# Expert loads around the first row gathers: two before them, ten behind them, in a two-layer encoder step

## The chip, the cores and the metric

The kernel runs on one core of one Trainium2 chip. The metric is device microseconds for one execution, the median of several runs. A profile is one further execution, recorded by the hardware.

## What is computed

Two layers of a streaming encoder, for 512 prompt frames and 32 frames of a running stream, 544 rows of 1024 values in float32. A layer is a token mixer and a mixture of experts, each with a residual:

```python
x = x + mix(rmsnorm(x, g_mix_norm))          # three parallel mixers, gates, out projection w_out
xn = rmsnorm(x, g_ffn_norm)
grp = argmax(xn @ w_router_group + b)        # one of 4 groups
top_v, top_i = top_k(expert_logits[grp], 2)  # two of the group's 4 experts
for e in range(16):
    h = silu(xn @ w_exp_gate[e]) * (xn @ w_exp_up[e])    # 1024 -> 256
    out += combine[:, e] * (h @ w_exp_down[e])           # 256 -> 1024
x = x + out
```

The change touches the passage from the out projection to the experts, in both layers.

## The kernel before

The kernel is written for the engines one by one: each has its own program, and semaphores order them (`wait_ge` waits, `then_inc` counts up). SP (SyncE) only issues DMAs, in the order of its program; what waits in it holds up everything behind it.

**Out projection and norm.** The 544 rows lie in five token tiles, four of 128 rows and one of 32, taken in the order `MID` = 4, 0, 1, 2, 3. TensorE multiplies each tile by the second half of `w_out` (lines L1418 to L1420; the semaphore `wo_mm` counts the tiles), VectorE adds the residual, ScalarE makes the norm's factor, and VectorE writes the scaled rows to `xrow` (L2322, counted by `fn_x`). Each tile's rows are then stored to `xrow_d` in DRAM (L789, SP; counted by `spill`, which also counts a store of the residual).

**Routing.** From the logits VectorE makes, expert by expert, one-hot tables and from these the numbers of the rows (`row_of`, L2840), which GpSimd needs for its gathers. TensorE does small products for it (L1532) with filler products between them (`busy`, L949; each `busy` product is two matmul rows in the profile), whose results nobody reads.

**Experts.** Each of the 16 experts has 96 places, so 12 tiles of 128 places hold three tiles for four experts. For tile j GpSimd gathers the 128 rows from `xrow_d` into one of two buffers (L901, `gather`), TensorE turns them (L1542, `turn_rows`), ScalarE and VectorE copy them out, TensorE multiplies by gate and up (L1554, `gate_up_tile`), the activation is made and turned (L1562), and TensorE multiplies by down (L1578, `down_tile`). ScalarE stores the results by DMA (L2190, 512 KB a tile). In TensorE's order the gate-up of tile j stands ahead of the down of tile j - 1. The buffer of a gather is free when the tile two before is turned.

**Weights.** An expert is 3 MB: gate, up and down, 1 MB each, loaded by SP (`load_gate_up` L618, `load_down` L623). There are six slots. The first six experts get them in order, a later one gets the slot of an earlier one, and SP issues its gate and up when the last gate-up that reads the slot is done (`gu_mm`), its down when the last down is done (`dn_mm`). The tile behind which an expert's slot is free is `freed_by(e)`:

```python
SLOT = [0, 1, 2, 4, 3, 5, 0, 1, 2, 4, 3, 1, 5, 4, 3, 0]
AT_HAND = 6
COL_TILES = [[(0, 0, 32), (0, 32, 32), (0, 64, 32), (1, 96, 32)], [(1, 0, 32), (1, 32, 32), (2, 64, 32), (2, 96, 32)], [(2, 0, 32), (3, 32, 32), (3, 64, 32), (3, 96, 32)]]
def last_tile(e):
    return 3 * (e // 4) + (0, 1, 2, 2)[e % 4]
def freed_by(e):
    return last_tile(max(x for x in range(e) if SLOT[x] == SLOT[e]))
```

Tile 9 thus reads experts 12 and 13; expert 13 has slot 4, which expert 9 leaves behind tile 7. By this rule the loads behind the first six experts are issued in the order 6, 7, 8, 9, 10, 12, 11, 15, 13, 14. Experts 0 and 1 are loaded during the out projection, experts 2 and 3 behind the store of the last token tile, experts 4 and 5 when the first two gathers have landed.

**Combination.** The last two tiles' results go to their rows by a product with a table `place`, which ScalarE copies from PSUM in two pieces (`places_out`); the rest is gathered.

Of the kernel before, what the change touches and what calls it, by code (L numbers as in the profile page):

```python
# [14 lines left out]
ACT = mybir.ActivationFunctionType  # L15
# [7 lines left out]
SEQ, DEC, PAST = 512, 32, 256  # L23
T = SEQ + DEC
# [4 lines left out]
TM = [128, 128, 128, 128, 32]  # L29
TO = [0, 128, 256, 384, 512]  # L30
MID = [4, 0, 1, 2, 3]
NTILE = len(TM)
# [26 lines left out]
SLOT = [0, 1, 2, 4, 3, 5, 0, 1, 2, 4, 3, 1, 5, 4, 3, 0]  # L59
AT_HAND = 6  # L60
# [91 lines left out]
def at(sem_per, layer, n):  # L152

    return layer * sem_per[1] + (n + sem_per[2])


def hybrid_streaming_encoder(nc, A, out):
    ctx = ExitStack()
    with ctx:
# [6 lines left out]
        def sem(name, per=0, start=0):  # L166

            return (ctx.enter_context(nc.semaphore(name)), per, start)
# [167 lines left out]
        xrow = [moe["ew5"][:, D * t:D * t + D] for t in range(4)] + [moe["yo_a"][:, :]]  # L336
# [21 lines left out]
        place = moe_r["ew0"][:, 1296:1296 + 2 * T].rearrange("p (i n) -> p i n", i=2)  # L358
# [18 lines left out]
        ps = ctx.enter_context(nc.psum_tensor("ps", [P, 8, 512], F32))  # L377

        xrow_d = dram("xrow_d", [T, D])
# [56 lines left out]
        xn_rdy = sem("xn_rdy", DC + 5)  # L436
        ones_in = (xn_rdy[0], DC + 5, DC)
        last_sum = (xn_rdy[0], DC + 5, DC + 1)
        spill = sem("spill", 16 + 16 * NTILE)
        masks_then_x = sem("masks_then_x", 32 + 16)  # L440
        tk_mm = sem("tk_mm", 10)
        tk_ev = sem("tk_ev", 10)
# [63 lines left out]
        mix_mm = sem("mix_mm", len(MIX_PE) * NMIX)  # L506
        mix_cp = sem("mix_cp", len(MIX_ACT) * NMIX)
        mix_dv = sem("mix_dv", len(MIX_DVE))
        h_two = sem("h_two", 11)
        lg_ev = (h_two[0], 11, 4)  # L510
        wo_hi = sem("wo_hi", 2 * DC)
        wo_lo = sem("wo_lo", 2 * DC)
        wo_half = sem("wo_mm", 2 * NTILE)
# [6 lines left out]
        fn_x = sem("fn_x", NTILE)  # L520
# [33 lines left out]
        ys_wr = sem("ys_wr", 16 * (TILES - 2))  # L554
        gath = [sem(f"gath{t}", 32) for t in range(NTILE)]
        cb_1 = sem("cb_1", 2 * 4)
        place_tail = sem("place_tail", 1)
        cmb_mm = sem("cmb_mm", 1 + NTILE)
        y_hi = (h_two[0], 11, 7)
        y_out = sem("y_out")  # L560
        passed = {eng.engine: sem(f"passed_{name}") for name, eng in (
            ("sync", nc.sync), ("gpsimd", nc.gpsimd), ("tensor", nc.tensor), ("scalar", nc.scalar), ("vector", nc.vector))}
# [51 lines left out]
        def load_gate_up(l, e, i):  # L614

            for m, nm in enumerate(("w_exp_gate", "w_exp_up")):
                src = A[nm].rearrange("l e r c -> (l e) r c")[bass.ds(l * NE + e, 1)]
                nc.sync.dma_start(gu_w[i][:, m], src.rearrange("o (p k) n -> p (o k) n", p=P)).then_inc(gu_in[i][0], 16)  # L618

        def load_down(l, e, i):  # L620

            src = A["w_exp_down"].rearrange("l e r c -> (l e) r c")[bass.ds(l * NE + e, 1)]
            nc.sync.dma_start(down_w[i], src.rearrange("o (p k) n -> p (o k) n", p=P)).then_inc(dn_in[i][0], 16)  # L623
# [8 lines left out]
        def _(sp):  # L632
# [50 lines left out]
            for l in range(DEPTH):  # L683
# [100 lines left out]
                stand(sp)  # L784
                load_gate_up(l, 1, SLOT[1])
                load_down(l, 1, SLOT[1])
                for p, t in enumerate(MID):
                    sp.wait_ge(fn_x[0], at(fn_x, l, p + 1))
                    sp.dma_start(xrow_d[TO[t]:TO[t] + TM[t], :], xrow[t][0:TM[t], :]).then_inc(spill[0], 16)  # L789
                sp.wait_ge(wo_mm[0], at(wo_mm, l, NTILE))  # L790
                stand(sp)
                for e in (2, 3):
                    load_gate_up(l, e, SLOT[e])
                    load_down(l, e, SLOT[e])
                sp.wait_ge(fn_x[0], at(fn_x, l, NTILE))
                sp.wait_ge(spill[0], at(spill, l, 16 + 16 * NTILE))
                for s in range(2):
                    sp.wait_ge(xg_in[s][0], at(xg_in[s], l, 16))
                stand(sp)
                for e in (4, 5):  # L800
                    load_gate_up(l, e, SLOT[e])
                    load_down(l, e, SLOT[e])

# [23 lines left out]
                with sp.If(spares > 0):  # L827
                    with sp.Fori(0, SPARE) as it:
                        n = spare(it)
                        e = sp.value_load(ints[0:1, bass.ds(it, 1)], min_val=0, max_val=NE - 1)  # L830
# [18 lines left out]
        def _(pool):  # L849
# [5 lines left out]
            for l in range(DEPTH):  # L855
# [45 lines left out]
                    pool.indirect_dma_start(xg[e % 2], None, xrow_d,  # L901
                                            bass.IndirectOffsetOnAxis(ap=row_of[:, e:e + 1], axis=0)).then_inc(xg_in[e % 2][0], 16)

                pool.wait_ge(spill[0], at(spill, l, 16 + 16 * NTILE))
                for e in range(NT):
                    gather(e)
                spares = spares_in_use(pool, l)
                with pool.If(spares > 0):
                    with pool.Fori(0, SPARE) as it:
                        n = spare(it)  # L910
# [30 lines left out]
        def _(pe):  # L941
# [4 lines left out]
            def busy(b, n, cols=512):  # L946

                for _ in range(n):
                    mm(bank(b, cols), ident, con[:, 0:cols], start=True, stop=True, skip_group_check=True)  # L949
# [10 lines left out]
            def combined(l, i, t, banks_, shares=()):  # L960

                m = TM[t]
                pe.wait_ge(y_hi[0], at(y_hi, l, 2))
                pe.wait_ge(y_lo[0], at(y_lo, l, i + 1))
                stand(pe)
                for a in range(2):
                    dst = bank(banks_[t] + a, 512, m)
                    mm(dst, place[:, i, TO[t]:TO[t] + m], y_high[i][:, 512 * a:512 * a + 512], start=(i == 0), stop=False, skip_group_check=True)
                    ins = mm(dst, place[:, i, TO[t]:TO[t] + m], y_low[i][:, 512 * a:512 * a + 512], start=False, stop=(i == 1 and not shares), skip_group_check=True)
                if shares:  # L970
                    pe.wait_ge(gath[t][0], at(gath[t], l, 32))
                for w in shares:
                    for a in range(2):
                        ins = mm(bank(banks_[t] + a), share[w, t], (g1, g2)[w][t][:, 512 * a:512 * a + 512], start=False, stop=(w == shares[-1]), skip_group_check=True)
                if i:
                    ins.then_inc(cmb_mm[0], 1)
# [10 lines left out]
            for l in range(DEPTH):  # L987
# [530 lines left out]
                for j in range(NTILE):  # L1518

                    n = NTILE - j  # L1520
# [95 lines left out]
                row_numbers(1, 7, 2)  # L1616
                busy(6, 2)
                row_numbers(2, 7, 4)
                busy(6, 4)
                turn_rows(0, 0)  # L1620
                busy(6, 2)
                row_numbers(3, 7, 6)
                busy(6, 1)
                for j in range(NT):
# [9 lines left out]
                places()  # L1634
                spares = spares_in_use(pe, l)
                turn_act(NT - 1, 1)
                pe.wait_ge(place_tail[0], at(place_tail, l, 1))
                down_tile(NT - 1)
                with pe.If(spares > 0):
                    pe.wait_ge(y_lo[0], at(y_lo, l, 2))  # L1640
                    with pe.Fori(0, SPARE) as it:
                        n = spare(it)
# [28 lines left out]
        def _(act):  # L1671
            f = nc.scalar.activation
# [10 lines left out]
            for l in range(DEPTH):  # L1683
# [410 lines left out]
                i = NMIX - 1  # L2094
# [97 lines left out]
                def places_out():  # L2192

                    act.wait_ge(cmb_mm[0], at(cmb_mm, l, 1))
                    f(place[:, :, SEQ:T], ps[:, 6, 0:2 * DEC].rearrange("p (i n) -> p i n", i=2), ACT.Copy).then_inc(place_tail[0], 1)
                    f(place[:, :, 0:SEQ], ps[:, 0:2, :], ACT.Copy).then_inc(y_hi[0], 1)

                def rows_up(i, halves_):
# [23 lines left out]
                with act.If(spares > 0):  # L2222
# [3 lines left out]
                    with act.Fori(0, SPARE) as it:  # L2226
                        n = spare(it)
# [16 lines left out]
        def _(dve):  # L2244
# [59 lines left out]
            for l in range(DEPTH):  # L2304
# [633 lines left out]
                def rows_down(i, halves_):  # L2938

                    n = len(halves_)  # L2940
                    for a in halves_:
                        dve.wait_ge(y_hi[0], at(y_hi, l, 1 if n == 1 else 3 + a))
                        cols_ = slice(1024 // n * a, 1024 // n * (a + 1))
                        ins = v_.scalar_tensor_tensor(out=y_low[i][:, cols_].rearrange("p (b n) -> p b n", b=2 // n),
                                                      in0=ps[:, 4 + 2 * i + a:4 + 2 * i + a + 2 // n, :], scalar=w_slot[:, i:i + 1],
                                                      in1=f32(y_high[i][:, cols_]).rearrange("p (b n) -> p b n", b=2 // n), op0=ALU.mult, op1=ALU.subtract)
                    ins.then_inc(y_lo[0], 1)
# [179 lines left out]
```

## Time and profile before

| What | Value |
|---|---|
| Time, median of 3 runs | 1313.29 us (1310.39 to 1313.69) |
| The profiled execution: time | 1315.3 us |
| The profiled execution: span from first to last instruction | 1313.2 us |
| TensorE matmul busy | 1237.6 us, 94% of the span |
| VectorE busy | 727.5 us, 55% |
| ScalarE busy | 572.9 us, 44% |
| GpSimd busy | 242.4 us, 18% |
| Moved by DMA | 221.78 MB, 169 GB/s on the mean |

In the profile PE is TensorE, DVE VectorE, ACT ScalarE, POOL GpSimd, SP SyncE. Lines such as L901 are lines of the kernel before. A DMA row shows the issue; the time to landing runs from the issue to the last byte's semaphore. The mean over the span hides stages with quite different loads on the DMA engines.

### The profile page before, as it was taken

How to read it: one execution, taken by the hardware profiler on the slowest of the kernel's cores; microseconds unless marked ns; L12 is line 12 of the kernel's file. 1: busy time of each engine (PE TensorE's matmuls, PEld its weight loads, DVE VectorE, ACT ScalarE, POOL GpSimd, SP SyncE). 2: the span in 40 equal slices, each digit the busy share in tenths (PEclk: the TensorE clock that was granted, in tenths of full speed). 3: DMA queues.
4: the chain of work that ended last, by engine and by line, in shares of the span. 5: the costliest groups of instructions: out<-in, count | busy, mean ns of one | idle time of the engine just before them, and what ended most of it. 6: DMA issues, size and time to landing. Idle time of an engine off the chain costs nothing.

```text
span 1313.2 us, 22299 instructions
## 1 busy us (share of the span) xinstructions
PE 1237.6 (94%) x8794; PEld 909.3 (69%) x8794; DVE 727.5 (55%) x1286; ACT 572.9 (44%) x1080; POOL 242.4 (18%) x191
## 2 busy tenths in 40 slices
PE   6998988899999999999889999889999999899997
PEld 5786765899998753333477877569999987533333
DVE  4646767776768341332565477568766763323225
ACT  5437856654556221111452387657545452111111
POOL 0301030343340000000433000403333300000003
PEclk9999999999999999999989999999999999999999
DMA  8235030123325449998813100302322363699955
GB/s 267 87 101 197 3 129 0 42 89 112 107 73 193 196 191 417 419 422 327 268 65 101 53 3 1 129 1 65 105 89 89 99 246 133 262 421 420 419 209 205
DMA packets 91103, 221.78 MB, mean 169 GB/s; under 512 B 16251, under 2 KB 60309, under 8 KB 77974
## 3 DMA queue, kind: packets, MB, share of 16 engines
q1 hardware_dynamic: 81126, 179.42, 36.9%
q0 software_dynamic: 6848, 30.02, 6.3%
q10 hardware_dynamic: 3024, 10.90, 2.1%
q8 instruction: 72, 1.18, 0.3%
q14 instruction: 33, 0.27, 0.1%
HBM read 195.95 MB, written 31.17 MB: 173 GB/s over the span
## 4 chain that ended last, share of the span: by engine, by line
PE 83%; DVE 6%; ACT 5%; issue 3%; DMA 2%; ACTq 0%; SPq 0%; PEldq 0%; DVEq 0%; POOLq 0%
PE ps L1554 13%; PE ps L1578 7%; PE ps L1364 6%; PE ps L1365 6%; PE ps L1366 6%; PE ps L997 4%; PE ps L999 4%; PE ps L998 4%; PE ps L1342 3%; PE ps L1418 2%; PE ps L1420 2%; PE ps L1419 2%; PE ps L1045 2%; PE ps L1198 2%; PE ps L1542 2%
## 5 line engine op out<-in xcount | busy, mean ns | idle before, releaser
L1554 PE MATMUL ps<-ew,xT 128*32 128x512 f32 x1536 | 169.4, 592 | 2.1 <-DVE xT L2956 2.1
L1554 PEld LDWEIGHTS ps<-ew,xT 128*32 128x32 f32 x1536 | 52.0, 110 | 114.1 <-issue 114.0
L1364 PE MATMUL ps<-big_r,work_r 128*128 128x272 f32 x384 | 111.6, 291 | 0.0
L1366 PE MATMUL ps<-big_r,wr_r 128*128 128x272 f32 x384 | 111.2, 290 | 0.0
L2315 DVE TENSOR_TENSOR wr_r<-wr,work_r 128x512 fp32r<-128x512 f32 (+4 forms) x134 | 97.5, 756 | 24.5 <-ACT work_r L1700 21.7
L1578 PE MATMUL ps<-ew,pool_out 128*32 128x512 f32 x768 | 87.4, 595 | 3.8 <-issue 1.9
L869 POOL TENSOR_TENSOR gate_m<-wr 128x512 f32<-128x512 f32 x24 | 33.7, 1405 | 250.5 <-PE ps L1366 250.1
L2179 ACT ACTIVATE acts<-ps 128x256 f32<-128x256 f32 x24 | 9.2, 383 | 151.9 <-PE ps L1554 151.9
L998 PE MATMUL ps<-x_ybr_r,work_r 128*128 128x272 f32 x256 | 74.1, 290 | 0.0
L1364 PEld LDWEIGHTS ps<-big_r,work_r 128*128 128x128 f32 x384 | 73.4, 191 | 0.0
L1366 PEld LDWEIGHTS ps<-big_r,wr_r 128*128 128x128 f32 x384 | 73.0, 190 | 0.0
L2315 DVE TENSOR_TENSOR gate_m_r<-gate_m,work_r 128x512 fp32r<-128x512 f32 x24 | 39.1, 1628 | 46.8 <-POOL wr L869 38.3
L1900 ACT ACTIVATE work<-ps 128x272 f32<-128x272 f32 x72 | 28.5, 395 | 83.7 <-PE ps L1366 83.7
L869 POOL TENSOR_TENSOR wr<-wr 128x512 f32<-128x512 f32 x48 | 63.3, 1320 | 8.7 <-DVE gate_m_r L2315 5.1
L901 POOL DMA_INDIRECT xg_a<-xrow_d,row_of x12 | 11.4, 952 | 276.6 <-DVE row_of L2840 178.3
L2840 DVE CAST row_of<-ps 128x1 int32<-128x1 f32 x24 | 3.8, 158 | 98.2 <-PE ps L1532 98.0
L1578 PEld LDWEIGHTS ps<-ew,pool_out 128*32 128x32 f32 x768 | 24.0, 109 | 49.0 <-issue 47.1
L2315 DVE TENSOR_TENSOR work<-ps,work 128x272 f32<-128x272 f32 x72 | 31.4, 437 | 47.5 <-PE ps L1366 46.7
L1365 PE MATMUL ps<-ksv_r,work_r 128*128 128x272 f32 x192 | 56.1, 292 | 0.0
L1365 PE MATMUL ps<-xn_r,work_r 128*128 128x272 f32 x192 | 55.5, 289 | 0.0
L997 PE MATMUL ps<-vv_r,work_r 128*128 128x272 f32 x192 | 55.5, 289 | 0.0
L1365 PE MATMUL ps<-xn_r,gate_m_r 128*128 128x272 f32 x192 | 55.4, 288 | 0.0
(421 smaller groups left out, 3380.4 us busy)
## 6 DMA issues: line engine op xcount, KB each, us to landing
wr<-in_w_in SPq DMA_DIRECT2D x64, 512.0 KB, 4.6
ew<-in_w_exp_gate SPq DMA_DIRECT2D x32, 1024.0 KB, 14.2
ew<-in_w_exp_up SPq DMA_DIRECT2D x32, 1024.0 KB, 16.5
ew<-in_w_exp_down SPq DMA_DIRECT2D x32, 1024.0 KB, 14.8
rows_d<-yo_a ACTq DMA_DIRECT2D x20, 512.0 KB, 8.3
wr<-in_w_out SPq DMA_DIRECT2D x16, 512.0 KB, 4.8
rows_d<-in_zeros POOLq DMA_DIRECT2D x13, 512.0 KB, 11.5
xres_d<-x_keep SPq DMA_DIRECT2D x2, 2048.0 KB, 8.3
```

Of the source, the lines that this page charges most:

```text
L869: nc.gpsimd.tensor_tensor(dst, a, b, op).then_inc(made[0], 1)
L997: mm(out_[h], w_hi, x_hi[:, c], start=first, stop=False, skip_group_check=True)
L998: mm(out_[h], w_hi, x_lo[:, c], start=False, stop=False, skip_group_check=True)
L999: ins = mm(out_[h], w_lo, x_hi[:, c], start=False, stop=last, skip_group_check=True)
L1342: ins = mm(bank(6 + k % 2, SEQ - P * j, P, P * j), vv_a[:, lo:lo + P], pt[:, k % 2, j, P * j:SEQ], start=(j == 0), stop=(j == 3), skip_gro ...
L1364: mm(bank(b, HALF), hi, x_hi, start=(k == 0 and name in ("A11", "A12", "S1")), stop=False, skip_group_check=True)
L1365: mm(bank(b, HALF), hi, x_lo, start=False, stop=False, skip_group_check=True)
L1366: ins = mm(bank(b, HALF), lo, x_hi, start=False, stop=(k == 3), skip_group_check=True)
L1554: ins = mm(ps[lo:lo + w, 2 + s, :], xT[s][:, k, lo:lo + w], gu_w[i][:, :, k, :], start=(k == 0), stop=(k == DC - 1), skip_group_check=True)
L1578: ins = mm(ps[lo:lo + w, 4 + 2 * s + a, :], ehT[:, P * k + lo:P * k + lo + w], down_w[i][:, k, 512 * a:512 * a + 512], start=(k == 0), sto ...
L1900: f(kept_sums[name], ps[:, 0, 0:HALF], ACT.Copy).then_inc(mix_cp[0], 1)
L2315: return v_.tensor_tensor(o_, a, b, op)
```

## The change

SP stores the rows of four of the five token tiles; GpSimd stores the last one, ahead of its gathers, with a semaphore of its own (`last_spill`). SP issues expert 2's gate and up when the out projection has ended, and expert 2's down and all of experts 3 to 5 when the first two gathers have landed. TensorE's filler around the first turn of rows is cut from four and two products to two and none. To free a semaphore for `last_spill`, the two copies of `place` are both counted by `y_hi`.

```diff
-        spill = sem("spill", 16 + 16 * NTILE)
+        spill = sem("spill", 16 * NTILE)
+        last_spill = sem("last_spill", 16)
...
-                for p, t in enumerate(MID):
+                for p, t in enumerate(MID[:-1]):
                     sp.wait_ge(fn_x[0], at(fn_x, l, p + 1))
                     sp.dma_start(xrow_d[TO[t]:TO[t] + TM[t], :], xrow[t][0:TM[t], :]).then_inc(spill[0], 16)
                 sp.wait_ge(wo_mm[0], at(wo_mm, l, NTILE))
                 stand(sp)
-                for e in (2, 3):
-                    load_gate_up(l, e, SLOT[e])
-                    load_down(l, e, SLOT[e])
+                load_gate_up(l, 2, SLOT[2])
                 sp.wait_ge(fn_x[0], at(fn_x, l, NTILE))
-                sp.wait_ge(spill[0], at(spill, l, 16 + 16 * NTILE))
+                sp.wait_ge(spill[0], at(spill, l, 16 * NTILE))
+                sp.wait_ge(last_spill[0], at(last_spill, l, 16))
                 for s in range(2):
                     sp.wait_ge(xg_in[s][0], at(xg_in[s], l, 16))
                 stand(sp)
-                for e in (4, 5):
+                load_down(l, 2, SLOT[2])
+                for e in range(3, AT_HAND):
                     load_gate_up(l, e, SLOT[e])
                     load_down(l, e, SLOT[e])
...
-                pool.wait_ge(spill[0], at(spill, l, 16 + 16 * NTILE))
+                pool.wait_ge(fn_x[0], at(fn_x, l, NTILE))
+                t = MID[-1]
+                pool.dma_start(xrow_d[TO[t]:TO[t] + TM[t], :], xrow[t][0:TM[t], :]).then_inc(last_spill[0], 16)
+                pool.wait_ge(spill[0], at(spill, l, 16 * NTILE))
+                pool.wait_ge(last_spill[0], at(last_spill, l, 16))
                 for e in range(NT):
                     gather(e)
...
                 row_numbers(2, 7, 4)
-                busy(6, 4)
+                busy(6, 2)
                 turn_rows(0, 0)
-                busy(6, 2)
                 row_numbers(3, 7, 6)
                 busy(6, 1)
...
-        place_tail = sem("place_tail", 1)
...
-                pe.wait_ge(place_tail[0], at(place_tail, l, 1))
+                pe.wait_ge(y_hi[0], at(y_hi, l, 2))
                 down_tile(NT - 1)
...
-                    f(place[:, :, SEQ:T], ps[:, 6, 0:2 * DEC].rearrange("p (i n) -> p i n", i=2), ACT.Copy).then_inc(place_tail[0], 1)
+                    f(place[:, :, SEQ:T], ps[:, 6, 0:2 * DEC].rearrange("p (i n) -> p i n", i=2), ACT.Copy).then_inc(y_hi[0], 1)
```

The other lines of the diff renumber the counts of `y_hi` by one.

## Rows read from the trace of the kernel before

**Rows 1.** The page: mean busy share of the 16 DMA engines, 40 slices

```profile
DMA  8235030123325449998813100302322363699955
```

**Rows 2.** Busy time by stretch; last columns granted clock, DMA share, GB/s

```profile
474.70:478.50 3.80, 3.23 (x21) 2.22 (x20) 3.23 (x8) 1.65 (x4) 0.00 (x0) 1.00 0.00 0
478.98:496.50 17.52, 14.61 (x63) 6.32 (x61) 8.03 (x27) 2.31 (x4) 2.92 (x3) 1.00 0.99 395
496.50:601.20 104.70, 103.29 (x961) 38.91 (x960) 31.68 (x97) 15.99 (x25) 8.65 (x9) 1.00 1.01 418
1146.20:1250.00 103.80, 102.39 (x944) 38.66 (x946) 31.12 (x97) 15.99 (x25) 8.11 (x9) 1.00 1.01 418
```

**Rows 3.** Single weight loads (expert 1; expert 13's up, both layers): issue, time to landing

```profile
L618 SPq DMA_DIRECT2D ew<-in_w_exp_gate x1: 328/328/328, 440.6 to 440.6; - x1
...
L623 SPq DMA_DIRECT2D ew<-in_w_exp_down x1: 431/431/431, 441.4 to 441.4; - x1
...
DMA to landing us min/median/max: 4.8/7.0/8.9
...
L618 SPq DMA_DIRECT2D ew<-in_w_exp_up x1: 436/436/436, 584.8 to 584.8; - x1
...
DMA to landing us min/median/max: 16.4/16.4/16.4
...
L618 SPq DMA_DIRECT2D ew<-in_w_exp_up x1: 539/539/539, 1235.8 to 1235.8; - x1
...
DMA to landing us min/median/max: 14.2/14.2/14.2
```

**Rows 4.** TensorE's timeline: gate-up of tiles 8 and 9, layer 0; tile 9, layer 1

```profile
589.27 7.08 PE L1554 MATMUL ps<-ew,xT 128*32 128x512 f32 x64
...
601.50 1.93 PE L1554 MATMUL ps<-ew,xT 128*32 128x512 f32 x16
...
1252.66 7.08 PE L1554 MATMUL ps<-ew,xT 128*32 128x512 f32 x64
```

**Rows 5.** GpSimd's DMAs: first gathers, last gathers, store of zeros; time to landing

```profile
L901 POOL DMA_INDIRECT xg_a<-xrow_d,row_of x1: 1022/1022/1022, 484.2 to 484.2; - x1
L901 POOL DMA_INDIRECT yo_b<-xrow_d,row_of x1: 959/959/959, 485.9 to 485.9; - x1
...
DMA to landing us min/median/max: 8.4/9.4/10.5
...
L925 POOL DMA_INDIRECT ew<-rows_d,slots x2: 943/944/945, 1281.0 to 1282.2; - x2
...
DMA to landing us min/median/max: 4.4/5.1/5.8
...
L866 POOL DMA_DIRECT2D rows_d<-in_zeros x1: 532/532/532, 96.2 to 96.2; - x1
...
DMA to landing us min/median/max: 4.7/4.7/4.7
```

**Rows 6.** VectorE's timeline, from the last scaled rows to the first row numbers

```profile
477.23 1.28 DVE L2322 SCALAR_TENSOR_TENSOR ew<-x_keep,small,ew 128x1024 f32<-128x1024 f32 x1 [0.34 <-ACT small L1692]
...
483.03 0.16 DVE L2840 CAST row_of<-ps 128x1 int32<-128x1 f32 x1
```

**Rows 7.** TensorE's timeline, filler to tile 0's gate-up, layer 0

```profile
486.64 3.68 PE L949 MATMUL ps<-con 128*128 128x512 f32 x8
492.63 1.16 PE L1542 MATMUL ps<-con,xg_a 128*128 128x128 f32 x8 [2.31 <-DMA xg_a<-xrow_d,row_of]
493.63 1.88 PE L949 MATMUL ps<-con 128*128 128x512 f32 x4
...
496.51 1.07 PE L1554 MATMUL ps<-ew,xT 128*32 128x512 f32 x8
```

**Rows 8.** Busy time by stretch, behind two waits of TensorE; clock third from last

```profile
1143.60:1147.00 3.40, 3.40 (x10) 1.42 (x9) 0.59 (x2) 0.40 (x1) 0.94 (x1) 0.50 1.01 404
666.90:672.50 5.60, 5.59 (x18) 4.80 (x19) 2.61 (x3) 1.02 (x1) 0.00 (x0) 0.50 0.00 0
```

More of the change, by code:

```diff
@@ L508, in hybrid_streaming_encoder @@
         mix_dv = sem("mix_dv", len(MIX_DVE))
-        h_two = sem("h_two", 11)
-        lg_ev = (h_two[0], 11, 4)
+        h_two = sem("h_two", 12)
+        lg_ev = (h_two[0], 12, 4)
         wo_hi = sem("wo_hi", 2 * DC)
@@ L556, in hybrid_streaming_encoder @@
         cb_1 = sem("cb_1", 2 * 4)
-        place_tail = sem("place_tail", 1)
         cmb_mm = sem("cmb_mm", 1 + NTILE)
-        y_hi = (h_two[0], 11, 7)
+        y_hi = (h_two[0], 12, 7)
         y_out = sem("y_out")
@@ L962, in combined @@
                 m = TM[t]
-                pe.wait_ge(y_hi[0], at(y_hi, l, 2))
+                pe.wait_ge(y_hi[0], at(y_hi, l, 3))
                 pe.wait_ge(y_lo[0], at(y_lo, l, i + 1))
@@ L2941, in rows_down @@
                     for a in halves_:
-                        dve.wait_ge(y_hi[0], at(y_hi, l, 1 if n == 1 else 3 + a))
+                        dve.wait_ge(y_hi[0], at(y_hi, l, 1 if n == 1 else 4 + a))
                         cols_ = slice(1024 // n * a, 1024 // n * (a + 1))
```

## Prediction

> **What bounds the kernel now.** I read the page first. TensorE is busy nearly all the time, so the first thought is that any wait taken off TensorE is time won. The DMA digits say to look twice: they hold two runs of three nines, one for each layer, and these lie on the expert stage [rows 1]. So the second view is the busy share by stretch. From the issue of the first load behind the out projection to the tenth expert tile, the 16 DMA engines are at 0.99 and then 1.01 of their time, and layer 1 shows the same; the short stretch just ahead, behind the out projection's end, shows 0.00 [rows 2]. The expert stage is fed by a DMA system with no time left in it, although TensorE is busy 103.29 of 104.70 us there.
>
> Whether that matters is read from the slack of each load: when it lands against when its tile starts. The tightest is expert 13. Its slot (4) comes free behind tile 7, so SP issues its gate and up late, and tile 9 needs them. In layer 0 its up is issued at 584.8 and lands 16.4 later, at 601.2 [rows 3]; tile 9's gate-up starts at 601.50 [rows 4]. That is 0.3 us of slack. In layer 1 it is 1235.8 + 14.2 = 1250.0 against 1252.66, so 2.7 us. With an empty queue a load of 1 MB lands 4.8 us after its issue, and each further one 2.45 us behind the one ahead (440.6 + 4.8 = 445.4 to 441.4 + 8.9 = 450.3, two loads later) [rows 3]. A latency of 16.4 is a backlog: expert 13 took its place behind loads that were still queued. From 479 to 601 the landings are paced by bytes: 38 loads (experts 2 to 10, 12, 11, 15, and 13's gate and up) of 2.45 us are 93 us; gathers and row writes, each of half a load's size, take the rest.
>
> So there are two clocks at this stage: TensorE's 12.2 us from tile 8 to tile 9 [rows 4], and the DMA backlog; at tile 9 of layer 0 they meet within 0.3 us. The change must be costed on both.
>
> **What TensorE wins at the start of the stage.** Before, gather 0 is issued at 484.2 [rows 5], 1.0 after the row numbers (483.03 + 0.16) [rows 6], and lands 8.4 later [rows 5] among 6 MB of loads issued from 478.98 on [rows 2]. TensorE turns the rows at 492.63 after 2.31 idle, runs two filler products and starts tile 0 at 496.51 [rows 7].
>
> After, the rows of the last token tile are stored by GpSimd. They are ready at 477.23 + 1.28 = 478.5 [rows 6]. No row shows such a store by GpSimd alone; the nearest is its first store of zeros, 4.7 us to landing [rows 5]. With GpSimd starting 0 to 1 us after its wait, as it does behind the row numbers, the store lands between 483.2 and 484.2; I take 483.7. SP no longer issues it, which nobody waits for. Gather 0 so starts at 484.7. A gather with few other transfers beside it is seen at the end of the kernel: 4.4 us for the first and 5.8 for the second, issued 1.2 later [rows 5]. The bounds for the first two gathers are thus these and the 8.4 and 10.5 of now; the DMA engines will be nearly empty beside them, so I take 4.4 and 5.5. Gather 0 lands at 489.1, gather 1 (issued about 486.0) at 491.5.
>
> The filler: eight filler rows of 3.68 stood ahead of the turn [rows 7]; half of them remain and end at 488.5, ahead of the gather. The four behind the turn (1.88) go, and the copies of the turned rows, with the work that remains, let tile 0 start 2.2 after the turn instead of 3.9: at 491.35, 5.2 us earlier. In layer 1 it is 1.7 more, since there the turn was followed by 3.40 us at a granted clock of 0.50, the lower of its two levels, half of which was lost [rows 8], and the shorter wait should not bring that. If this were all, the sum would be -(5.2 + 6.9) = -12.1.
>
> **What the DMA system loses.** Expert 2's gate and up now start about 474.9, in the stretch with 0.00: 2 x 2.45 = 4.9 us of transfer done early. Its down and experts 3 to 5 (ten loads) wait for both gathers, so for 491.5; before, experts 2 and 3 bridged that time. In the old order the bytes began to flow at 478.98 + (4.8 - 2.45) = 481.3 and never paused. In the new one, weights flow again at 491.5 + 0.15 + 2.35 = 494.0. Of the 12.7 us between, 4.9 (expert 2) and 2.5 (two gathers of half a load) stand for work that was done; 5.3 are lost. Bounds: with gather 1 issued no earlier than now (485.9) and landing after 4.4, 4.0; with its 10.5 of now, 10.2. I take 5.2. Nothing returns them before tile 9: the loads behind are issued earlier with TensorE, but into a queue that does not run empty before expert 13.
>
> Besides, while TensorE waits at tile 9, one gather and one write of a tile's rows, now issued about that moment, go ahead of expert 13's last bytes: up to 2 x 1.2, at least 0; I take 1.5.
>
> Tile 9 of layer 0 then starts at 601.2 + 5.2 + 1.5 + 0.3 = 608.2 instead of 601.50: +6.7. TensorE gets there at 601.50 - 5.2 = 596.3 and waits 12 us: the 5.2 won are spent in that wait. In layer 1: 1250.0 + 5.2 + 1.5 + 0.3 = 1257.0 instead of 1252.66: +4.3, after 11 us. Tile 8 (expert 11) may already wait a little of it. Behind tile 9 the queue is short (two loads of expert 14 in the 12 us of a tile), so nothing is given back or lost.
>
> A TensorE idle for that long will come back at the lower level. Two rows bound it: 3.40 us at 0.50 behind the wait of layer 1's gather, 5.60 us at 0.50 behind a longer one at the start of layer 1 [rows 8]; half of either is lost, 1.7 or 2.8, and nothing if the level did not fall. I take 2.2 a layer, 4.4.
>
> The renumbered semaphores (the place copies count in y_hi, place_tail goes) add no instruction and keep each wait behind the same copy: nothing. GpSimd's new wait has only gathers behind it, costed above. SP's wait for the gathers is the one it had, with ten loads behind it instead of six.
>
> Sum: 6.7 + 4.3 + 4.4 = +15.4. On the profiled execution's own 1315.3 that is 1330.7; that execution lies 2.0 above the median of 1313.3, so 1328.7 for the median.
>
> A rule on such gathers gives another price. The Trainium skill ("DMA: Bandwidth & Descriptors", section "Anatomy of one DMA — SWDGE (gpsimd) path") puts a GpSimd DMA at about 2.0 us and its bytes at 436 GB/s, an estimate of 3.2 us for half a MB; the trace's 4.4 is longer. By it the weights would restart about 2.3 us sooner in each layer, and the sum would be about +10.8.
>
> **The rivals.** *The win at the start is kept* (faster). It takes that expert 13 still arrives in time, so DMA engines that move the same bytes some 5% faster once the first gathers no longer cross them. For it: TensorE shows no weight wait now. Against it: 0.3 us of slack at shares of 1.01 [rows 2 to 4]. It decides at tile 9: faster only if the late restart costs less than the slack. Time: 1313.3 - 12.1 = 1301.2.
>
> *The losses stay small* (no change): the lower bound, 4.0 a layer, nothing passing ahead, no lower clock: 601.2 + 4.0 + 0.3 - 601.50 = 4.0 and 1250.0 + 4.0 + 0.3 - 1252.66 = 1.6; +5.6, and with 1 us less a layer within 0.3% (3.9 us), about what a measurement of this kernel can tell from no change. Time: about 1317.
>
> *The store by GpSimd is late* (the gathers are not early, and it is slower still). VectorE works on the routing from 478.5 to 483.2 with gaps of at most 0.3 us (13 rows, the first and the last shown) [rows 6]. If GpSimd can't write descriptors beside it, the store starts only then and lands at 487.9, gather 0 starts at 488.9 instead of 484.7, and weights and tile 9 move by the same 4.2 in each layer: 1328.7 + 8.4 = 1337. Against it: gather 0 was issued beside VectorE work in 1.02 us, hardly more than the 0.94 at the end [rows 5]. The Trainium skill ("SBUF — State Buffer", section "SBUF: two separate sides") warns of this: some VectorE operations lock GpSimd out while it writes descriptors, and DMAs from SP are immune. The 1.02 of that gather hardly bears it out.
>
> **How the numbers follow.** Weights late as summed: 0.62, with 1319 to 1336 as its own range. Store late: 0.12. Small losses: 0.10, of which 0.08 within the bound. Win kept: 0.16. So slower by over 0.3%: 0.76; same 0.08; faster 0.16. The range takes in all but the kept win and the far tail: 1311 to 1339.
>
> **What would show it.** In the new profile: tile 0's gate-up near 491.3; expert 2's down issued near 491.7 and a DMA share well under 1 between 483 and 494; then tile 9's gate-up near 608 and 1257 after some 12 us of idle TensorE, followed by a granted clock of 0.50. I am wrong if tile 9 starts earlier than 601.5, if the gathers take 8 us beside empty engines, or if expert 13 lands in 12 us or less behind the same loads.

## The result and the profile after

The changed kernel takes 1330.37 us (median of 4 runs, 1328.69 to 1331.88) against 1313.2 us for the kernel before (median of 4 runs, 1310.39 to 1313.69): a ratio of 1.0125, 95% interval 1.0103 to 1.0146, so 1.25% slower. The profiled execution of it took 1329.3 us with a span of 1327.2. The lines of the program from the edit on are up to four higher: L949, L1542, L1554 and L1578 of before are L953, L1546, L1558 and L1582 of after.

The last product of the out projection starts at 473.77 in layer 0 of after and at 474.33 in before, 0.56 later; in layer 1 at 1130.28 against 1123.97. Times are compared by their distance from there, and a time with a plus sign is that distance. First the page of after, its row of DMA digits, which answers to [rows 1]:

```profile
DMA  8235030133226359997813100302223263799945
```

The row hardly differs. Both runs of three nines are still there; in each layer the slice ahead of them is a tenth higher than before and the one behind them a tenth lower. A slice is 33 us long, so the page shows neither the pause in the loads nor the wait behind it. The busy time by stretch does (PE, PEld, DVE, ACT, POOL busy; granted clock, DMA share, GB/s), for [rows 2] and [rows 8]:

```profile
473.77:494.00 20.23, 19.07 (x112) 8.86 (x114) 11.65 (x35) 3.96 (x8) 3.52 (x4) 1.00 0.61 215
494.00:606.94 112.94, 100.14 (x928) 37.58 (x920) 31.67 (x97) 17.03 (x26) 8.66 (x9) 0.97 1.01 419
1130.28:1150.51 20.23, 19.06 (x112) 8.86 (x114) 11.58 (x35) 3.96 (x8) 3.56 (x4) 1.00 0.62 213
1150.51:1263.79 113.28, 100.18 (x928) 37.56 (x920) 31.59 (x97) 17.03 (x26) 8.74 (x9) 0.98 1.01 419
...
474.70:478.50 3.80, 3.23 (x18) 2.26 (x18) 3.27 (x9) 1.65 (x4) 0.00 (x0) 1.00 0.84 300
478.50:484.00 5.50, 4.91 (x21) 1.75 (x20) 4.86 (x18) 0.22 (x1) 0.94 (x2) 1.00 0.65 270
484.00:494.00 10.00, 10.00 (x70) 4.25 (x72) 3.03 (x10) 2.09 (x3) 2.59 (x3) 1.00 0.56 172
...
607.03:610.45 3.42, 3.42 (x17) 0.93 (x21) 0.00 (x0) 0.00 (x0) 0.00 (x0) 0.50 1.01 422
1263.90:1269.30 5.40, 5.40 (x28) 1.54 (x32) 0.00 (x0) 0.00 (x0) 0.00 (x0) 0.50 0.95 397
```

The same four stretches of before, cut at the same distance from that product and at the landing of expert 13's up (layer 1 at 1250.00):

```profile
474.33:494.56 20.23, 16.75 (x76) 8.49 (x75) 11.55 (x34) 3.96 (x8) 1.98 (x2) 1.00 0.76 302
494.56:601.20 106.64, 105.23 (x970) 39.53 (x968) 31.84 (x98) 15.99 (x25) 9.59 (x10) 1.00 1.01 419
1123.97:1144.20 20.23, 16.88 (x75) 8.52 (x74) 11.54 (x34) 3.95 (x8) 2.09 (x3) 0.99 0.76 301
1144.20:1250.00 105.80, 104.39 (x946) 39.25 (x948) 31.12 (x97) 15.99 (x25) 8.94 (x10) 0.99 1.01 417
```

This is a balance of bytes. In the first 20.23 us TensorE does more than before (19.07 busy instead of 16.75), and the DMA system less: 215 instead of 302 GB/s. That is 4.35 MB instead of 6.11, so 1.76 MB late; at 419 GB/s they take 4.2 us. The DMA system then works at 1.01 in both kernels, so nothing catches up, and the second stretch is 6.3 us longer: the 4.2, and 2.1 for 0.9 MB more that were moved in it. The two stretches of 3.80 and 10.00 show both signs: 0.84 of the DMA time is now used where [rows 2] had 0.00, and 0.56 where it had 0.99.

The landing of expert 13's gate and up, issue to landing, for [rows 3]:

```profile
L618 SPq DMA_DIRECT2D ew<-in_w_exp_up x1: 444/444/444, 578.3 to 578.3; - x1
...
DMA to landing us min/median/max: 25.8/27.2/28.6
...
L618 SPq DMA_DIRECT2D ew<-in_w_exp_up x1: 457/457/457, 1234.9 to 1234.9; - x1
...
DMA to landing us min/median/max: 26.3/27.6/28.9
```

The up is the longer of each pair: 578.3 + 28.6 = 606.9 and 1234.9 + 28.9 = 1263.8. It is issued earlier than before (584.8 in [rows 3]) and lands later. TensorE's timeline (start, time, operation, idle time before it), from the filler to tile 0, then tiles 8 and 9 of layer 0 and of layer 1, for [rows 4] and [rows 7]:

```profile
486.07 1.96 PE L953 MATMUL ps<-con 128*128 128x512 f32 x4
487.99 1.16 PE L1546 MATMUL ps<-con,xg_a 128*128 128x128 f32 x8
...
490.15 1.07 PE L1558 MATMUL ps<-ew,xT 128*32 128x512 f32 x8
...
584.68 7.07 PE L1558 MATMUL ps<-ew,xT 128*32 128x512 f32 x64 [1.66 <-issue]
...
607.03 8.79 PE L1558 MATMUL ps<-ew,xT 128*32 128x512 f32 x64 [9.91 <-issue]
...
1241.30 7.07 PE L1558 MATMUL ps<-ew,xT 128*32 128x512 f32 x64 [1.72 <-issue]
...
1263.90 9.74 PE L1558 MATMUL ps<-ew,xT 128*32 128x512 f32 x64 [10.16 <-issue]
```

The turn has no wait ahead of it any more, and tile 0 starts at +16.38 instead of +22.18 (layer 1: +16.42 instead of +23.70). Tile 9 starts at +133.26 instead of +127.17 (layer 1: +133.62 instead of +128.69). The word "issue" ahead of the long wait hides its cause: it is the time to 607.03, and the load that landed at 606.94 is expert 13's up. Behind both waits a tile takes 8.79 and 9.74 us where it takes 7.07 at full clock, since the granted clock is 0.50, the lower of its two levels, for 3.42 and 5.40 us, as the stretches from 607.03 and 1263.90 above show.

Last GpSimd's store and the first two gathers, for [rows 5]:

```profile
478.52 0.60 POOL L906 DMA_DIRECT2D xrow_d<-ew  x1 [84.11 <-DVE ew L2325]
483.66 1.02 POOL L901 DMA_INDIRECT xg_a<-xrow_d,row_of  x1 [4.54 <-DMA xrow_d<-ew]
485.34 0.96 POOL L901 DMA_INDIRECT yo_b<-xrow_d,row_of  x1 [0.66 <-issue]
```

```profile
L906 POOL DMA_DIRECT2D xrow_d<-ew x1: 596/596/596, 478.5 to 478.5; - x1
...
DMA to landing us min/median/max: 4.3/4.3/4.3
...
L901 POOL DMA_INDIRECT xg_a<-xrow_d,row_of x1: 1022/1022/1022, 483.7 to 483.7; - x1
...
DMA to landing us min/median/max: 4.3/4.7/5.2
```

The store lands at 478.5 + 4.3 = 482.8, 0.2 behind the first row numbers (VectorE writes them until 482.62), so gather 0 starts at +9.89, where it had +9.86 before. What is won lies in the landing: the gathers take 4.3 and 5.2 instead of the 8.4 and 10.5 of [rows 5]. SP issues expert 2's down at 490.69, 0.17 behind the second landing.

### The profile page after: what moved, and what is told of

Its sections match the earlier page's. It is cut to its first block, busy times and chain, and to the rows that moved or that the text cites. A ratio compares the mean times of both kernels' runs of the same rounds, so it can differ in the third digit from the quotient of the medians.

```text
span 1327.2 us, 22271 instructions
## 1 busy us (share of the span) xinstructions
PE 1233.4 (93%) x8778; PEld 904.7 (68%) x8778; DVE 726.5 (55%) x1286; ACT 573.1 (43%) x1080; POOL 243.7 (18%) x193
## 3 DMA queue, kind: packets, MB, share of 16 engines
q8 instruction: 72, 1.18, 0.4%
## 4 chain that ended last, share of the span: by engine, by line
PE 83%; DVE 6%; ACT 6%; issue 5%; DMA 0%; ACTq 0%; SPq 0%; PEldq 0%; DVEq 0%
PE ps L1558 13%; PE ps L1582 7%; PE ps L1369 6%; PE ps L1368 6%; PE ps L1370 6%; PE ps L1001 4%; PE ps L1003 4%; PE ps L1002 3%; PE ps L1346 3%; PE ps L1422 2%; PE ps L1423 2%; PE ps L1424 2%; PE ps L1049 2%; PE ps L1202 2%; PE ps L1546 2%
## 5 line engine op out<-in xcount | busy, mean ns | idle before, releaser
L1558 PE MATMUL ps<-ew,xT 128*32 128x512 f32 x1536 | 173.8, 605 | 25.4 <-issue 23.5
L1558 PEld LDWEIGHTS ps<-ew,xT 128*32 128x32 f32 x1536 | 51.9, 112 | 142.7 <-issue 142.7
L1582 PE MATMUL ps<-ew,pool_out 128*32 128x512 f32 x768 | 87.4, 595 | 3.7 <-issue 1.8
L1582 PEld LDWEIGHTS ps<-ew,pool_out 128*32 128x32 f32 x768 | 24.0, 109 | 48.9 <-issue 47.0
L2976 DVE COPY pool_out<-ps 128x256 f32<-128x256 f32 x24 | 10.1, 422 | 82.9 <-PE ps L1566 82.9
## 6 DMA issues: line engine op xcount, KB each, us to landing
ew<-in_w_exp_up SPq DMA_DIRECT2D x32, 1024.0 KB, 28.6
```

The costliest lines, as they stand in the source:

```text
L1558: ins = mm(ps[lo:lo + w, 2 + s, :], xT[s][:, k, lo:lo + w], gu_w[i][:, :, k, :], start=(k == 0), stop=(k == DC - 1), skip_group_check=True)
L1582: ins = mm(ps[lo:lo + w, 4 + 2 * s + a, :], ehT[:, P * k + lo:P * k + lo + w], down_w[i][:, k, 512 * a:512 * a + 512], start=(k == 0), sto ...
```

## The experiments

Ratios are to runs of the kernel before on the same chip. Tile starts are counted from the same product of the out projection, layer 0 and layer 1. Each run's rows carry the line numbers of its own program. The theory, called debt theory in the expectations, is that of the prediction: bytes not moved during the pause in the loads are still missing at tile 9.

**The filler alone.** The kernel before, with only the filler rows cut:

```diff
-                busy(6, 4)
-                turn_rows(0, 0)
                 busy(6, 2)
+                turn_rows(0, 0)
                 row_numbers(3, 7, 6)
```

> The kernel before with nothing changed but the filler around the first turn (four and two products become two and none). Theory of the byte debt (the time is set at tile 9, where expert 13's bytes land): tile 0 starts about 1.7 us earlier in each layer, but tile 9 of layer 0 had 0.3 us of slack and that of layer 1 2.7, so 0.3 and 1.7 are kept and a wait of about 1.4 us appears ahead of tile 9 of layer 0: about -2 us in all, ratio 0.998 to 0.999. Rival (the missing filler lets TensorE's clock fall and is itself the loss): slower, +2 to +6 us, ratio 1.002 to 1.005, with a granted clock of 0.50 behind the first turn in both layers. No wall at tile 9: -3.5 us and no wait there.

Measured: 1313.75 us, ratio 1.0005 (0.9989 to 1.0021). Tile 0 at +22.19 and +20.96, where before has +22.18 and +23.70. In layer 0 nothing is won. TensorE's timeline shows the turn, then the granted clock of the stretch behind it:

```profile
495.14 1.97 PE L1542 MATMUL ps<-con,xg_a 128*128 128x128 f32 x8 [3.99 <-DMA xg_a<-xrow_d,row_of]
```

```profile
495.14:500.61 5.47, 5.47 (x23) 2.75 (x27) 0.76 (x2) 0.60 (x1) 0.94 (x1) 0.50 1.02 419
```

The wait is 3.99 us instead of the 2.31 of [rows 7], the turn takes 1.97 instead of 1.16, and the clock is at 0.50 for 5.47 us of work. The filler taken out ahead of the turn became wait, and the low clock took what the filler behind it would have given. In layer 1 the clock is at 0.50 behind the turn too, but it was there before as well [rows 8], and tile 0 comes 2.7 us sooner. So the low clock that the rival named came in both layers, and its 2 to 6 us did not. The gain that I expected at tile 0 of layer 0 isn't there, and there is no wait at tile 9, so this run says nothing on the loads.

**The store alone.** The kernel before, with the last rows stored by GpSimd; experts 2 and 3 are loaded within half a us of the same moment as before, behind the same rows (the renumbered semaphores are in it too):

```diff
-                for p, t in enumerate(MID):
+                for p, t in enumerate(MID[:-1]):
...
+                sp.wait_ge(fn_x[0], at(fn_x, l, NTILE))
                 for e in (2, 3):
...
+                pool.wait_ge(fn_x[0], at(fn_x, l, NTILE))
+                t = MID[-1]
+                pool.dma_start(xrow_d[TO[t]:TO[t] + TM[t], :], xrow[t][0:TM[t], :]).then_inc(last_spill[0], 16)
```

> The kernel before with nothing changed but the store of the last token tile's rows, by GpSimd; SP issues the loads of experts 2 and 3 when those rows are ready, as before. Debt theory: loads and gathers keep their places within 0.3 us, so no change: ratio 0.999 to 1.001. Rival (the store by GpSimd is late beside VectorE's work and delays the gathers): the first gather starts 2 us or more later than 484.2, and the time is 2 to 8 us longer.

Measured: 1327.3 us, ratio 1.0109 (1.007 to 1.0148). GpSimd's timeline, the store's landing, and TensorE's first turn:

```profile
480.17 0.60 POOL L907 DMA_DIRECT2D xrow_d<-ew  x1 [84.11 <-DVE ew L2327]
490.07 1.02 POOL L902 DMA_INDIRECT xg_a<-xrow_d,row_of  x1 [9.30 <-DMA xrow_d<-ew]
...
498.71 1.54 PE L1547 MATMUL ps<-con,xg_a 128*128 128x128 f32 x6 [7.31 <-DMA xg_a<-xrow_d,row_of]
```

```profile
L907 POOL DMA_DIRECT2D xrow_d<-ew x1: 596/596/596, 480.2 to 480.2; - x1
...
DMA to landing us min/median/max: 9.0/9.0/9.0
```

A clear miss, and the most useful one. The store is issued in the same 0.60 us, but it lands after 9.0 us, among six loads of 1 MB that SP issues from 479.62 to 482.29. The gathers are late by that, TensorE waits 7.31 and 7.40 us, its clock is low behind both waits, and tile 0 starts at +28.60 and +28.80. There is no wait at tile 9. The VectorE work beside the store is that of the change, where it landed in 4.3 us, so the loads make the difference. The edits are thus not independent: GpSimd's store is cheap in the change only because the new load order leaves 2 MB beside it instead of 6.

**The load order alone.** The kernel before, with SP storing all rows and the filler kept, and the loads in the new order:

```diff
-                for e in (2, 3):
-                    load_gate_up(l, e, SLOT[e])
-                    load_down(l, e, SLOT[e])
-                sp.wait_ge(fn_x[0], at(fn_x, l, NTILE))
+                load_gate_up(l, 2, SLOT[2])
+                store(NTILE - 1)
...
-                for e in (4, 5):
+                load_down(l, 2, SLOT[2])
+                for e in range(3, AT_HAND):
```

> The kernel before with the new order of the loads alone (expert 2's gate and up at the out projection's end, its down and experts 3 to 5 behind both gathers); SP stores all rows and the filler stays. Debt theory: the loads restart as in the changed kernel, so tile 9 starts within 1 us of where it does there (607.0 and 1264 in the profile) and the whole loss is there: ratio 1.011 to 1.013; tile 0 starts some 3 us later than in the changed kernel, so the wait ahead of tile 9 is that much shorter, 6 to 7 us instead of 9.9. Rival (filler or store make a good part of the loss): ratio under 1.006.

Measured: 1331.53 us, ratio 1.0135 (1.0095 to 1.0175): the whole loss of the change without its other two parts. SP's timeline, then tile 9 of both layers on TensorE:

```profile
479.77 0.33 SPq L790 DMA_DIRECT2D xrow_d<-ew  x1
493.92 0.33 SPq L623 DMA_DIRECT2D ew<-in_w_exp_down  x1
...
610.61 8.99 PE L1557 MATMUL ps<-ew,xT 128*32 128x512 f32 x64 [9.91 <-issue]
...
1268.09 7.49 PE L1557 MATMUL ps<-ew,xT 128*32 128x512 f32 x44 [9.20 <-issue]
```

SP issues nothing from 479.77 to 493.92. Tile 0 is already at +19.58 in both layers with the long filler and SP's store (which lands 6.0 us after its issue, behind expert 2's 2 MB), and tile 9 is late at +135.04 and +133.89. The store by GpSimd and the shorter filler win another 3.2 us at tile 0, and none of it at the end: the change's ratio of 1.0125 and this kernel's 1.0135 lie inside each other's intervals. Two sizes missed. Tile 9 of layer 0 is 1.8 us later than in the change, where I had expected 1 at most: SP's store lands later, gather 0 starts 0.9 behind that landing at +11.07 instead of +9.89, and SP takes up the loads again at +18.35 instead of +16.92. And the wait at tile 9 is 9.91 and not 6 to 7; what is shorter is the wait at tile 8, 0.24 instead of 1.66.

**No load ahead of the gathers.** The changed kernel with expert 2's gate and up behind the gathers too:

```diff
-                load_gate_up(l, 2, SLOT[2])
                 sp.wait_ge(fn_x[0], at(fn_x, l, NTILE))
...
-                load_down(l, 2, SLOT[2])
-                for e in range(3, AT_HAND):
+                for e in range(2, AT_HAND):
```

> The changed kernel with no load ahead of the gathers: expert 2's gate and up too wait for the first two gathers. Debt theory: 4.9 us of transfer that filled the empty stretch behind the out projection move behind the gathers; the store and the gathers land up to 0.8 us sooner with nothing beside them; so tile 9 starts about 4.1 us later per layer than in the changed kernel, the wait ahead of it is 14 us: ratio to the kernel before 1.017 to 1.020. Rival (the loss is a fixed cost of waiting, whatever the bytes): 1.0125, or less, since the gathers come sooner.

Measured: 1338.91 us, ratio 1.0179 (1.0143 to 1.0216). TensorE's tiles 3, 8 and 9 of layer 0:

```profile
530.66 8.52 PE L1556 MATMUL ps<-ew,xT 128*32 128x512 f32 x64 [3.98 <-issue]
...
593.15 7.07 PE L1556 MATMUL ps<-ew,xT 128*32 128x512 f32 x64 [1.14 <-issue]
...
615.51 7.05 PE L1556 MATMUL ps<-ew,xT 128*32 128x512 f32 x48 [9.92 <-issue]
```

Tile 9 is at +138.92 and +138.47, 5.7 and 4.9 us behind the change, for 2 MB (two loads of 2.45 us) that start later. Two megabytes late cost about their transfer time, eight tiles behind the one that reads them. The wait at tile 9 is still 9.92 us and not the 14 that I expected, for tile 3 waits too now, for 3.98 us, and tile 8 for 1.14. The store by GpSimd now has no load beside it:

```profile
L904 POOL DMA_DIRECT2D xrow_d<-ew x1: 596/596/596, 481.4 to 481.4; - x1
...
DMA to landing us min/median/max: 2.9/2.9/2.9
```

It lands 1.4 us sooner than in the change, but gather 0 starts at +9.86 instead of +9.89: here it waits for the row numbers.

**Waiting for one gather.** The changed kernel, with SP waiting only for the first gather:

```diff
-                for s in range(2):
-                    sp.wait_ge(xg_in[s][0], at(xg_in[s], l, 16))
+                sp.wait_ge(xg_in[0][0], at(xg_in[0], l, 16))
```

> The changed kernel with SP waiting for the first gather alone before it issues the ten loads. Debt theory: the loads restart about 2.5 us sooner (the landing of gather 0 instead of gather 1), gather 1's bytes are all but through by then, so tile 9 starts 2 to 2.6 us sooner in each layer, and tile 8's wait of 1.7 us goes: ratio 1.008 to 1.010, wait ahead of tile 9 about 7.5 us. Rival (loads beside a gather cost what they win): 1.0125.

Measured: 1327.93 us, ratio 1.0102 (1.0062 to 1.0143). Tile 9 at +132.85 and +132.39, sooner by 0.4 and 1.2 us than in the change. The interval holds both the 1.008 to 1.010 of the theory and the rival's 1.0125, so the traces have to tell. Tile 8 of layer 0, then busy time by stretch, the same two as above:

```profile
586.71 7.07 PE L1557 MATMUL ps<-ew,xT 128*32 128x512 f32 x64 [1.29 <-issue]
```

```profile
476.19:496.42 20.23, 19.06 (x112) 8.86 (x114) 11.59 (x35) 3.96 (x8) 3.52 (x4) 1.00 0.68 249
496.42:608.90 112.48, 100.13 (x928) 37.58 (x920) 31.69 (x97) 17.01 (x26) 8.62 (x9) 0.97 1.01 418
```

The first stretch moves 249 x 20.23 = 5.0 MB instead of 4.35, worth 1.6 us at 418 GB/s; of these only 0.4 and 1.2 reach tile 9. The direction is that of the theory and the size is below it; which transfers take up the rest isn't settled.

Tile 8's wait did not go (1.29 and 0.88 us), and that at tile 9 is 9.88 and 9.93 instead of the 7.5 expected. One reading covers these misses. Where tile 8 waits for its loads, tile 9 starts a fixed time behind it, however late the loads are: 22.35 and 22.60 us in the change, 22.35 in layer 0 of the load order alone, 22.36 in both layers with no load early, 22.33 and 22.37 here. The long wait at tile 9 is then set by what SP loads between the experts of tile 8 and expert 13, and a further delay of the loads shows at tile 8 and ahead of it.

**Expert 15's place.** Experts 12, 11 and 15 stand ahead of 13 in SP's order. Tile 11 reads expert 15, tile 9 expert 13. The changed kernel with expert 15's loads behind those of expert 13, to tell whether the loss is anything else than bytes ahead of tile 9:

```diff
+def behind(e):
+    return 7 if e == 15 else freed_by(e)
...
-                        if freed_by(e) == j:
+                        if behind(e) == j:
...
-                            if freed_by(e) == j - 1:
+                            if behind(e) == j - 1:
...
```

> The changed kernel with expert 15's three loads issued behind expert 13's gate and up (expert 15 is needed two tiles later); bytes, stores, gathers and filler as in the changed kernel. Debt theory: three loads of 2.45 us no longer stand ahead of expert 13, its up lands 7.4 us earlier, the waits ahead of tile 9 fall from 9.9 and 10.2 to 2 or 3 us, and the low clock behind them (1.7 us a layer) goes or stays: 15 to 18 us back, ratio to the kernel before 0.998 to 1.002. Rival (the loss at tile 9 comes from TensorE or from experts 2 to 5 themselves being late, not from the queue ahead of expert 13): no change, ratio 1.0125.

Measured: 1308.21 us, ratio 0.9966 (0.9948 to 0.9984). Faster than the change by 22 us by the medians (21 by the ratios) and than the kernel before by 0.3%. TensorE, tiles 8 to 10 of layer 0, then tiles 8 and 9 of layer 1:

```profile
584.92 7.07 PE L1563 MATMUL ps<-ew,xT 128*32 128x512 f32 x64 [1.71 <-issue]
...
597.37 7.07 PE L1563 MATMUL ps<-ew,xT 128*32 128x512 f32 x64
...
609.78 7.07 PE L1563 MATMUL ps<-ew,xT 128*32 128x512 f32 x64 [0.51 <-issue]
...
1231.45 8.77 PE L1563 MATMUL ps<-ew,xT 128*32 128x512 f32 x64 [2.16 <-issue]
...
1245.37 7.08 PE L1563 MATMUL ps<-ew,xT 128*32 128x512 f32 x64
```

The wait of 9.9 us at tile 9 is gone, and so is the low clock behind it; tile 9 starts 12.45 us behind tile 8. In layer 1 the wait of 2.16 us at tile 8 has a low clock behind it, and that tile takes 8.77. The first stretch still moves only 217 GB/s: the same bytes are late, but 3 MB (7.4 us) of expert 15 no longer stand ahead, and what passed ahead during the wait (2.1) doesn't either; together 9.5 of the 9.9. More came back than the 15 to 18 us that I had put down.

**The same move without the change.** The kernel before with expert 15 late, the same edit:

> The kernel before with expert 15's loads behind expert 13's. Debt theory: nothing waited for weights there, so expert 13's up lands some 7 us ahead of its tile and the time does not move: ratio 0.999 to 1.001. Rival (the order of expert 15 helps whatever else, so that its run says nothing about the change): ratio under 0.997.

Measured: 1315.15 us, ratio 1.0006 (0.998 to 1.0032). Expert 13's up lands at 596.4 there (layer 0) and tile 9 starts at 604.8; the 8 us between, nobody uses. So the 22 us are no gain of the move as such; it gives back what the late restart had cost.

**Both.** The changed kernel with one gather waited for and expert 15 late (the two diffs above):

> The changed kernel with both: the loads restart at the landing of the first gather, and expert 15's loads stand behind expert 13's. With expert 15 late alone, waits of 1.7 and 0.5 us (layer 0) and 2.2 us with 1.7 us of low clock behind it (layer 1) remain. Debt theory: 2.5 us more in each layer remove nearly all of them and the win at the first turn is kept: 1301 to 1304 us, ratio 0.990 to 0.994. Rival (something else than bytes sets those waits): as with expert 15 late alone, 0.9966.

Measured: 1305.06 us, ratio 0.994 (0.9914 to 0.9967), the lowest median of all, if a little above what I had expected; its interval and that of expert 15 late alone overlap. What is left of waits is 0.92 and 1.18 us at tile 8 and about half a us at tile 10.

**Can the wait at tile 8 be won too?** The version with expert 15 late, and expert 12's gate and up behind expert 11's:

```diff
-    return 7 if e == 15 else freed_by(e)
+    return {12: 5, 15: 7}.get(e, freed_by(e))
```

> The changed kernel with expert 15's loads behind expert 13's, and now expert 12's gate and up behind expert 11's as well (tile 8 reads 11, tile 9 reads 12 and 13). In the run with expert 15 late alone TensorE waited 1.71 and 2.16 us at tile 8 for expert 11's up, and expert 13's up landed 0.10 us (layer 0) and 2.21 us (layer 1) ahead of tile 9. If the bytes ahead of a tile set its start (my theory), expert 11 lands 4.9 us sooner and the wait at tile 8 goes, but just as many bytes stand ahead of expert 13: in layer 0 the wait moves to tile 9 (1.6 us, tile 9 stays at +123.4 behind the out projection's end), in layer 1 tile 9 comes 2 us sooner (+123.3); the median is 1306 (ratio 0.994 to 0.9955). If the waits are each their own (rival: a tile waits only for its own loads' place in the queue), both are won and tile 9 starts at +121.7 and +121.5, median 1303 (ratio 0.992).

Measured: 1308.21 us, ratio 0.9954 (0.9938 to 0.9971). TensorE, tiles 8 and 9 of layer 0, then tile 9 of layer 1:

```profile
585.01 7.08 PE L1563 MATMUL ps<-ew,xT 128*32 128x512 f32 x64
600.28 2.73 PE L1563 MATMUL ps<-ew,xT 128*32 128x512 f32 x13 [2.83 <-issue]
...
1244.96 1.49 PE L1563 MATMUL ps<-ew,xT 128*32 128x512 f32 x12 [2.51 <-issue]
```

Tile 8 doesn't wait, and tile 9 waits 2.83 and 2.51. It starts at +124.36 and +124.05 where the run with expert 15 late alone had +123.43 and +125.36; the rival's +121.7 and +121.5 are out. The wait moved by one tile, as the bytes say, and came out some 0.9 us longer than I had worked out.

The same edit on the version with one gather waited for and expert 15 late:

> The version with one gather waited for and expert 15 late, and expert 12's gate and up behind expert 11's. By the theory that the bytes ahead of tile 9 set its start the wait of 0.92 and 1.18 us at tile 8 moves to tile 9, whose start stays at +122.9 and +123.1; the time stays within 0.1% of that version's 0.994. By the rival tile 9 starts 0.9 and 1.2 us sooner, ratio 0.992.

Measured: 1305.16 us, ratio 0.9934 (0.9909 to 0.9958): no change. Tile 8 waits no more, tile 9 waits 0.85 and 1.02, and starts at +122.39 and +122.80 (before that edit +122.90 and +123.12). That is 0.5 and 0.3 us sooner, between the theory's nothing and the rival's 0.9 and 1.2; the interval of the ratio holds the rival's 0.992 too, so it is the run above that excludes the rival.

## Why the prediction was right

Right: slower, by this mechanism, 1328.7 forecast and 1330.37 measured. That the two lie so close is in part luck, as misses of the terms cancel. By its steps, with the measured times of layer 0 moved by the 0.56 us to the clock of [rows 2 to 7]:

- *The start of the stage.* The store was to land at 483.7 and landed at 483.4; gather 0 to start at 484.7 and land at 489.1: 484.2 and 488.5; gather 1 to land at 491.5: 491.1. I had put gather 0 one us behind the store; it starts 1.0 behind the row numbers as before, and in the run with no load early, where the store lands 1.4 us sooner, it starts no sooner. The 4.4 and 5.5 us that I took for the gathers (4.4 and 5.8 at the end of the kernel [rows 5]) were 4.3 and 5.2. Tile 0 was to be 5.2 and 6.9 us earlier and was 5.8 and 7.3. The 1.7 us more of layer 1 are no property of that layer: in the kernel before with expert 15 late it was layer 0 whose clock fell behind the turn (tile 0 at +23.71, layer 1 at +21.99), behind a wait of 2.20 us, and 2.12 in the layer where it did not.
- *The store's price* was right for a reason that the prediction did not give. I took 4.7 us from a store of zeros and reasoned only on VectorE. What sets it is the loads beside it: 2.9 us with none, 4.3 with 2 MB ahead, 9.0 with 6 MB around it. The rival of the late store has a real mechanism, but another one than mine: with VectorE busy 4.86 of the 5.50 us behind 478.50 the store was issued in 0.60 us, 0.57 behind its rows, and what made it late in the run of the store alone were the loads. The Trainium skill ("SBUF — State Buffer", section "SBUF: two separate sides") would have GpSimd locked out of its descriptor writes by some VectorE operations; this trace, with those 0.60 and 0.57 us, doesn't bear that out here.
- *The bytes lost.* 5.2 us a layer were predicted; the balance says 4.2 (1.76 MB). 1.5 were predicted for what passes ahead of expert 13, at most 2.4; it was 2.1 in layer 0. In layer 1 the second stretch is 7.5 us longer (113.28 against 105.80), so 3.2 beside the 4.2. One gather and one row write explain 2.1 to 2.4 of it; the last us of layer 1 isn't traced to a transfer. The two misses cancel: 6.3 against 6.7 in layer 0.
- *Tile 9* was to start 6.7 and 4.3 us later and started 6.1 and 4.9 later, after waits of 9.91 and 10.16, with 1.66 and 1.72 more ahead of tile 8, which the prediction named as possible: 11.6 and 11.9 in all, for 12 and 11.
- *The low clock* was to cost 2.2 a layer. Half of 3.42 and of 5.40 us is 1.7 and 2.7, so 4.4 for both as predicted, but by layer it is either bound rather than the mean: that the sum fits is luck.
- *The sum* of these measured terms is 6.1 + 4.9 + 1.7 + 2.7 = 15.4, the forecast's own number. The two profiled executions differ by 14.0: behind the expert stage of layer 0, where before has 5.60 us of work at a clock of 0.50 [rows 8], after has 3.40, worth 1.1 us the other way. The median moved by 17.2, which the ratio's interval (13.5 to 19.2 us) covers together with the 15.4.
- *The win kept* is excluded by tile 9, and the run with expert 15 late shows what it takes: with expert 13 in time the early start is worth 0.3 to 0.6%, not the 12.1 us (0.9%) of that rival, for there are still 1.7 and 2.2 us of wait at tile 8. The run with expert 12 behind 11 shows that these belong to the same bytes. The rival's price left out that tile 8 stands as close to the DMA backlog as tile 9 does.
- *The gather's price.* The Trainium skill ("DMA: Bandwidth & Descriptors", section "Anatomy of one DMA — SWDGE (gpsimd) path") gave an estimate of 3.2 us for half a MB; the trace has 4.3 and 5.2 for the gathers and 2.9 for a store alone. By that figure the sum was +10.8; the 15.4 from the trace's own rows held.

What the prediction did not see is how narrow the loss is. It took the order of the loads as given; three megabytes that are needed two tiles later stood ahead of expert 13, and moving them turns the change from 1.25% slower into 0.3 to 0.6% faster.

## What to carry to other kernels

Where the DMA share is 1.0 for a hundred microseconds, count bytes against the tile that has the least slack: a pause in the loads costs its bytes there, however far on, and a start won on the compute engine is spent in that wait. Before loads are held back for a few short transfers, look whether the order of those behind follows the order of need; there the loss can be given back. And edits that share the DMA engines are not priced one by one: the store that costs 4.3 us beside 2 MB costs 9.0 beside 6.

## What the runs showed of the hardware

A store of 512 KB by GpSimd is issued in 0.60 to 0.65 us each time, but lands after 2.9, 4.3 or 9.0 us, with no load, 2 MB or 6 MB of SP's beside it; SP's own store took 3.0 us when issued ahead of the six loads and 6.0 behind two (layer 0). TensorE's clock behind a short wait is no fixed cost: with the whole filler and waits of 2.1 to 2.3 us ahead of the first turn it fell to 0.50 in one layer of two, in the kernel before and in that kernel with expert 15 late. With the filler cut and waits of 3.99 and 3.87 us it fell in both, for 5.47 us of work in layer 0 and about 3.4 in layer 1. That the filler would have prevented it isn't shown. Two waits of TensorE of nearly the same length, 9.91 and 10.16 us, were followed by 3.42 and 5.40 us of work at 0.50; what makes the difference these runs don't show.
